# Mixture-of-experts stage on one core: eight weight slots in place of six, and loops over experts written out four times

## Chip, cores and metric

The kernel runs on one core of a Trainium2 chip. The metric is the device time of one execution in microseconds (us): the median of three runs for the kernel before, and of runs on the same chip where kernels are compared.

## The reference, cut to what matters

Three blocks run one after the other on a sequence of 256 tokens with 1,024 features, all in float32: a convolution and gating block that ends in a mixture of experts, a retention and recurrent-unit block, and a linear-attention and state-space block. The change lies in the mixture of experts: 32 experts, each token goes to four of them.

```python
def _moe(h, w_router, b_router, w_gu, b_gu, w_dn, b_dn):
    logits = (xt @ w_router + b_router).astype(jnp.float32)
    top_logits, top_idx = lax.top_k(logits, TOP_K)
    top_w = jax.nn.softmax(top_logits, axis=-1)
    ...
    def expert_block(args):
        tok, e = args
        xb = xt_pad[tok]
        gate, up = jnp.split(xb @ w_gu[e] + b_gu[e], 2, axis=-1)
        gate = jnp.minimum(gate, SWIGLU_LIMIT)
        up = jnp.clip(up, -SWIGLU_LIMIT, SWIGLU_LIMIT)
        act = (up + 1) * (gate * jax.nn.sigmoid(SWIGLU_ALPHA * gate))
        return act @ w_dn[e] + b_dn[e]
```

Per expert, `w_gu` is 1,024 x 2,048 and `w_dn` 1,024 x 1,024: 12.6 MB in float32.

## The kernel before

Each engine has its own program, written out by hand in order, and the engines meet at semaphores. No scheduler moves anything.

**Weights.** SP's queue loads every weight matrix in chunks of 2 MB (128 partitions x 16 KB) into a ring `W` of six slots (`RING`, L27). A chunk's landing adds 16 to `w_landed[slot]`; TensorE (PE) waits for it before its first use and adds 1 to `chunk_done` after the last use, and SP issues the load of chunk n once chunk n-6 is done (L365, L366). 30 chunks are used ahead of the experts; each expert takes six, four of `w_gu` and two of `w_dn`, so that chunk j of every expert lies in slot j. The experts' loads stand in a hardware loop of SP over 32 experts (L347 to L359).

**One expert.** The main block takes up to 64 tokens. On PE (function `expert` of the tensor engine's program, L835 to L883) it is: the bias matmuls L838, 32 matmuls of gate and up with a chunk's landing waited for at every second `k` (L845), the gathering of the next expert's rows (L759), transposes of the activation and of the next rows (L856, L766), 16 matmuls of the down projection (L867), a transpose (L772) and the scatter into the four PSUM banks of the result (L879). VectorE (DVE) does the clipping and the product (L1697 to L1703), ScalarE (ACT) the sigmoid and copies. A float32 matmul that isn't a transpose shows in the trace as two matmuls and two weight loads.

**Extra blocks.** An expert with more than 64 tokens does one extra block for each further 32 tokens, ahead of its main block (function `extras`, L826 to L832, and `extra_block`, L779 to L824). PE, DVE and ACT each read from the table `TABI` how many there are (two `value_load`s, L827 and L828) and branch over the extra block's code if there are none (`pe.If`, L829).

**The loop.** PE, DVE and ACT run experts 0 to 30 in a hardware loop that holds one expert's code, and expert 31 from a second copy behind it. On PE:

```python
with pe.Fori(0, NE - 1) as e:        # L888
    expert(e, False)
expert(NE - 1, True)
```

**On-chip memory.** `BIG` holds ten tiles of 2,048 columns (8 KB of a partition each, `ROW`), used over and over. While the experts run, the rows `H2` lie in tile 0, `H2T` (used by the router alone) in tile 1, small tiles of the experts in parts of tiles 1, 3 and 5 to 7 (`XR`, `ACTV`, `XRX`, `XETX`, `SCX` in tile 1; `GX`, `GWX`, `ACTTX`, `YEX`, `ZW` in tile 3), the gate and up biases `BGU` in tile 4, the down biases `BDN` in tile 7, the gain `MA` in tile 9.

Of the kernel before, what the change touches and what calls it, by code (L numbers as in the profile page):

```python
# [21 lines left out]
T = 256  # L22
# [4 lines left out]
RING = 6  # L27
NV = 2
# [129 lines left out]
def build(nc, A, out):  # L158
# [20 lines left out]
    with ExitStack() as ctx:  # L179
# [49 lines left out]
        w_landed = [sem(f"w_landed{i}") for i in range(RING)]  # L229
# [14 lines left out]


# [93 lines left out]
        def _(sp):  # L339
# [5 lines left out]
            for name, kind, chunks in units:  # L345
                if kind == "moe":
                    with sp.Fori(0, NE) as e:  # L347
                        gu = A["w_gu"][0, bass.ds(e, 1)].rearrange("e (k p) n -> p (e k) n", p=P)
                        dn = A["w_dn"][0, bass.ds(e, 1)].rearrange("e (k p) n -> p (e k) n", p=P)
                        for j in range(6):  # L350

                            sp.wait_ge(chunk_done, e * 6 + (pre + j - RING + 1))
                            flat_w = W[:, j].rearrange("p k n -> p (k n)")
                            if j < 4:
                                sp.dma_start(flat_w.rearrange("p (a n) -> p a n", a=2), gu[:, 2 * j:2 * j + 2, :]) \
                                    .then_inc(w_landed[j], 16)
                            else:
                                sp.dma_start(flat_w.rearrange("p (a n) -> p a n", a=4), dn[:, 4 * (j - 4):4 * (j - 3), :]) \
                                    .then_inc(w_landed[j], 16)  # L359
# [26 lines left out]
        BGU = BIG[0:2 * NE, 4 * ROW:4 * ROW + D]  # L386
# [6 lines left out]
        SELB = BIG[0:2 * NE, E5 + 1920:E5 + 1920 + BLK]  # L393

        XR, ACTV = BIG[:, ROW:ROW + 512], BIG[:, ROW + 1024:ROW + 1536]
        XRX, XETX = BIG[:, ROW + 512:ROW + 768], BIG[:, ROW + 768:ROW + 1024].rearrange("p (k s) -> p k s", k=KT)
        SCX = BIG[:, ROW + 1536:ROW + 1792]
        GX = BIG[:, 3 * ROW:3 * ROW + 64].rearrange("p (t s) -> p t s", t=TT)
        GWX = BIG[:, 3 * ROW + 128:3 * ROW + 384].rearrange("p (t s) -> p t s", t=TT)
        ACTTX = BIG[:, 3 * ROW + 512:3 * ROW + 768].rearrange("p (k s) -> p k s", k=KT)  # L400
        YEX = BIG[:, 3 * ROW + 1024:3 * ROW + 1280]
        ZW = BIG[:, 3 * ROW + 1536:3 * ROW + 1664]
# [4 lines left out]
        def gu_w(k):  # L407
            return W[:, k // 2].rearrange("p k n -> p (k n)").rearrange("p (a n) -> p a n", a=2)[:, k % 2, :]
# [160 lines left out]
        def _(pe):  # L569
# [205 lines left out]
            def landed(e, j):  # L775
                pe.wait_ge(w_landed[j], e * 16 + 16 * (pre // RING + 1))
# [1343 lines left out]
```

## Time and profile before

| | us |
|---|---|
| median of three runs | 2657.14 (2654.07 to 2665.64) |
| the profiled execution | 2659.79 |
| its span | 2658.0 |
| PE busy | 2259.1 (85%) |
| DVE busy | 878.8 (33%) |
| ACT busy | 462.4 (17%) |
| POOL busy | 213.5 (8%) |

All times inside the execution count from the start of the span. The experts' stage runs from about 424 us, ahead of expert 0's first matmul, to about 1490 us. A row of a timeline or of a line's list names the source line, the engine and the operation; PEld is PE's weight load, PEldq is PE's sequencer, which branches, waits and sets registers, SPq is the queue of the loads. The DMA queues q8 and q14 are of the kind "instruction": they fetch the engines' programs. The half-speed clock of PE shows as 0.50 in the column of the granted clock.

### The profile page before, as it was taken

Reading aid. Unit: us, or ns where it says so; the run is one execution under the profiler, and the core shown is the slowest. Engines: PE = TensorE matmul, PEld = TensorE weight load, DVE = VectorE, ACT = ScalarE, POOL = GpSimd, SP = SyncE. Lnnn points to the kernel's source line nnn. Section 1 sums busy time; section 2 is a strip of 40 time slices with the busy share of each in tenths; the row PEclk is TensorE's granted clock in tenths of the full one; section 3 lists DMA queues with packets and bytes.
Section 4 is the critical chain, followed back from the end, with each engine's and each line's share of the span. In section 5 each row is a group of like instructions: output and inputs, shape, how many; then the busy total and the mean of one; then the engine's idle time right before and its main releaser. Section 6 shows DMA issues by size and latency. Waiting matters only on the chain.

```text
span 2658.0 us, 29317 instructions
## 1 busy us (share of the span) xinstructions
PE 2259.1 (85%) x11201; PEld 1152.0 (43%) x11202; DVE 878.8 (33%) x1884; ACT 462.4 (17%) x857; POOL 213.5 (8%) x206
## 2 busy tenths in 40 slices
PE   5999867899999989998898599879998955655988
PEld 4744443433333333333433374436445832222873
DVE  1397142222212112222121323221203059999011
ACT  1011110111111111111110112202111045544000
POOL 0000000000000000000000000000010036566000
PEclk8999888999999999999999799999999976666999
DMA  9553474499999989998789644232353410000130
GB/s 350 176 190 140 161 285 187 196 417 418 418 417 418 418 339 418 418 418 339 291 335 417 233 158 155 98 131 102 126 162 131 159 64 0 0 0 0 67 123 16
DMA packets 158859, 591.14 MB, mean 222 GB/s; under 512 B 5339, under 2 KB 6943, under 8 KB 125903
## 3 DMA queue, kind: packets, MB, share of 16 engines
q1 hardware_dynamic: 152496, 573.08, 55.1%
q0 software_dynamic: 4416, 16.40, 2.0%
q10 hardware_dynamic: 1887, 0.81, 0.1%
q8 instruction: 43, 0.70, 0.1%
q14 instruction: 17, 0.14, 0.0%
HBM read 589.23 MB, written 1.05 MB: 222 GB/s over the span
## 4 chain that ended last, share of the span: by engine, by line
PE 67%; issue 11%; DMA 5%; DVE 5%; POOL 5%; ACT 3%; POOLq 2%; DVEq 2%; ACTq 0%; SPq 0%
PE PS L595 22%; PE PS L845 16%; PE PS L583 9%; PE PS L867 8%; DMA W<-in_w_gu 3%; PE PS L879 2%; DMA W<-in_w_dn 2%; POOL BIG L540 2%; POOLq L550 2%; POOL BIG L551 1%; PE PS L640 1%; PE PS L838 1%; PE PS L802 1%; POOL BIG L539 1%; DVE BIG L1703 1%
## 5 line engine op out<-in xcount | busy, mean ns | idle before, releaser
L595 PE MATMUL PS<-W,BIG 128*128 128x512 f32 x1344 | 590.3, 601 | 14.1 <-DVE BIG L2088 10.7
L845 PE MATMUL PS<-W,BIG 128*64 128x512 f32 x2048 | 451.2, 598 | 3.4 <-DMA W<-in_w_gu 3.4
L595 PEld LDWEIGHTS PS<-W,BIG 128*128 128x128 f32 x1344 | 258.3, 193 | 336.5 <-issue 319.9
L583 PE MATMUL PS<-BIG,W 128*128 128x256 f32 x1664 | 363.0, 381 | 3.3 <-ACT BIG L333 2.1
L583 PEld LDWEIGHTS PS<-BIG,W 128*128 128x128 f32 x1664 | 317.2, 191 | 49.3 <-ACT BIG L333 3.1
L845 PEld LDWEIGHTS PS<-W,BIG 128*64 128x64 f32 x2048 | 144.7, 138 | 309.3 <-issue 301.2
L867 PE MATMUL PS<-W,BIG 128*64 128x512 f32 x1024 | 229.2, 601 | 8.4 <-ACT BIG L1229 8.4
L1697 DVE TENSOR_SCALAR BIG<-PS 128x512 f32<-128x512 f32 (+1 forms) x38 | 24.7, 649 | 426.1 <-PE PS L845 379.8
L867 PEld LDWEIGHTS PS<-W,BIG 128*64 128x64 f32 x1024 | 71.1, 138 | 146.2 <-issue 128.8
L640 PE MATMUL PS<-K,BIG 128*128 128x128 f32 (+2 forms) x209 | 42.4, 376 | 86.8 <-DVEq L1753 22.7
L1061 PE MATMUL PS<-TAB,CTW 128*32 128x256 f32 x128 | 34.2, 634 | 92.0 <-DVE BIG L2069 91.7
L1225 ACT ACTIVATE BIG<-BIG 128x512 f32<-128x512 f32 x32 | 20.2, 631 | 492.1 <-DVE BIG L1697 492.1
L1692 DVE COPY BIG<-PS 128x256 f32<-128x256 f32 x32 | 13.6, 425 | 253.8 <-PE PS L879 253.8
L1507 DVE SCALAR_TENSOR_TENSOR BIG<-BIG,PC 128x255 f32<-128x255 f32 (+29 forms) x240 | 93.9, 466 | 3.2 <-issue 1.2
L2040 DVE SCALAR_TENSOR_TENSOR BIG<-K,BIG 128x256 f32<-128x256 f32 x64 | 58.6, 957 | 100.2 <-ACT BIG L1391 100.2
L493 POOL DMA_DIRECT2D V<-in_norm_in_g x1 | 0.5, 536 | 1125.2 <-DVE X L1522 1125.2
L640 PEld LDWEIGHTS PS<-K,BIG 128*128 128x128 f32 (+2 forms) x209 | 34.1, 194 | 97.5 <-issue 26.4
L879 PE MATMUL PS<-BIG 64*128 64x256 f32 x512 | 63.9, 387 | 13.8 <-ACT BIG L1232 13.8
L1061 PE MATMUL PS<-BIG,CTW 128*32 128x256 f32 x256 | 65.1, 606 | 0.0
L1861 DVE TENSOR_TENSOR X<-X,PS 128x1024 f32<-128x1024 f32 x6 | 7.3, 1220 | 171.9 <-PE PS L595 171.9
L879 PEld LDWEIGHTS PS<-BIG 64*128 64x128 f32 x512 | 52.0, 186 | 21.1 <-issue 21.1
L759 PE MATMUL PS<-BIG 128*64 128x512 f32 x256 | 60.4, 592 | 0.0
(422 smaller groups left out, 2114.9 us busy)
## 6 DMA issues: line engine op xcount, KB each, us to landing
W<-in_w_gu SPq DMA_DIRECT2D x128, 2048.0 KB, 14.2
W<-in_w_dn SPq DMA_DIRECT2D x64, 2048.0 KB, 15.7
W<-in_w_in SPq DMA_DIRECT2D x24, 2048.0 KB, 8.6
W<-in_w_mod SPq DMA_DIRECT2D x12, 2048.0 KB, 10.2
W<-in_gla_w_in SPq DMA_DIRECT2D x10, 2048.0 KB, 7.9
W<-in_s_w_in SPq DMA_DIRECT2D x8, 2048.0 KB, 8.9
W<-in_s_w_glu SPq DMA_DIRECT2D x8, 2048.0 KB, 8.0
W<-in_w_out SPq DMA_DIRECT2D x6, 2048.0 KB, 7.8
```

What stands on the lines that cost most here:

```text
L540: pool.tensor_tensor(JC, JC, IS, ALU.subtract).then_inc(ev("s5_sums"), 1)
L550: pool.drain()
L583: ins = pe.matmul(ps[:, m // 2, (m % 2) * T:(m % 2 + 1) * T], slot(c0 + i)[:, k, m * P:(m + 1) * P], lhs(i * KT + k), start=i + k == 0, st ...
L595: ins = pe.matmul(ps[:, t, :], lhs(i * KT + k)[:, t * P:(t + 1) * P], w[:, k, :], start=i + k == 0, stop=last_chunk and k == KT - 1)
L640: ins = pe.transpose(PS[0:c, 4 + n % 2, j * P:j * P + r], a, ident[0:r, 0:r])
L759: ins = pe.matmul(PS[hh[h], 3, :], G[:, t, :], H2[:, t, h * CH:(h + 1) * CH], start=t == 0, stop=t == TT - 1, skip_group_check=True)
L845: ins = pe.matmul(PS[hh[h], g, :], XET[:, k, :], gu_w(k)[:, g * D + h * CH:g * D + (h + 1) * CH], start=False, stop=k == KT - 1, skip_grou ...
L867: ins = pe.matmul(PS[hh[h], 2, :], ACTT[:, k, :], dn_w(k)[:, h * CH:(h + 1) * CH], start=k == 0, stop=k == KT - 1, skip_group_check=True)
L879: ins = pe.matmul(PS[:, 4 + q, t * T:(t + 1) * T], SC[r, t * P:(t + 1) * P], YE[r, (q % 2) * T:(q % 2 + 1) * T], start=False, stop=False, ...
L1061: ins = pe.matmul(PS[32 * q:32 * q + 32, 6 + par, 0:T], CTW[par][:, w_, q].rearrange("p b i -> p (b i)"), r_[hb][:, j, :], start=m == 0, s ...
L1507: ins = dve.scalar_tensor_tensor(cv[:, k, lag:], ya[:, k, 0:T - lag], pcol(r), cv[:, k, lag:], ALU.mult, ALU.add)
L2040: ins = dve.scalar_tensor_tensor(ANG[:, j, :], iota_t, TC[par][:, 0, 2 * hb + j:2 * hb + j + 1], RND[:, j, :], ALU.mult, ALU.subtract)
```

## The change

It has four parts.

- **Ring.** While the experts run, the ring has eight slots (`MRING`). Slots 6 and 7 are tiles 1-2 and 3-4 of `BIG`. Ahead of the experts and behind them it has six, and the first six chunks behind the experts go to slots 0 to 5, each once the chunk eight before it is done. The first loads into slots 6 and 7 wait for the router's matmuls and for the first residual.
- **Loops.** Chunk j of expert e now lies in slot (6e + j) mod 8, which repeats every four experts. PE's loop holds four experts' code and makes 7 passes (experts 0 to 27); experts 28 to 31 are written out behind it. SP's loop holds four experts' loads and makes 7 passes, behind four experts written out. The loops of DVE and ACT hold one expert as before.
- **Small tiles.** What lay in tiles 1, 3 and 4 moves to unused columns of tiles 8 and 9; `BGU` and `SELB` move to partitions 64 to 127, `BGU` into the columns of `BDN`.
- **Semaphores.** Four events of ahead of the experts become one that counts to four.

```diff
+MRING, LOOP = 8, 4
...
+        post = pre + 6 * NE
+
+        def slot_landed(eng, n):
+            before = n // RING if n < post else pre // RING + 6 * NE // MRING + (n - post) // RING
+            eng.wait_ge(w_landed[n % RING], 16 * (before + 1))
+
+        def moe_slot(i):
+            return W[:, i].rearrange("p k n -> p (k n)") if i < RING else BIG[:, (2 * (i - RING) + 1) * ROW:(2 * (i - RING) + 3) * ROW]
...
-                    with sp.Fori(0, NE) as e:
+                    def expert_chunks(e, r, begins):
...
                         for j in range(6):
-                            sp.wait_ge(chunk_done, e * 6 + (pre + j - RING + 1))
+                            m = 6 * r + j
+                            if begins and m < RING:
+                                sp.wait_ge(chunk_done, pre + m - RING + 1)
+                            elif begins and m < MRING:
+                                sp.wait_ge(ev("logits_done"), 1)
+                                sp.wait_ge(ev("x1_ready"), 1)
                             else:
+                                sp.wait_ge(chunk_done, e * 6 + (pre + j - MRING + 1))
+                            a, rows = (2, gu[:, 2 * j:2 * j + 2, :]) if j < 4 else (4, dn[:, 4 * (j - 4):4 * (j - 3), :])
+                            sp.dma_start(moe_slot(m % MRING).rearrange("p (a n) -> p a n", a=a), rows) \
+                                .then_inc(w_landed[m % MRING], 16)
+
+                    for r in range(LOOP):
+                        expert_chunks(r, r, True)
+                    with sp.Fori(1, NE // LOOP) as i:
+                        for r in range(LOOP):
+                            expert_chunks(i * LOOP + r, r, False)
...
-                    if n >= RING:
+                    if post <= n < post + RING:
+                        sp.wait_ge(chunk_done, post - MRING + (n - post) + 1)
+                    elif n >= RING:
                         sp.wait_ge(chunk_done, n - RING + 1)
...
-            def landed(e, j):
-                pe.wait_ge(w_landed[j], e * 16 + 16 * (pre // RING + 1))
+            def landed(i, r, j):
+                m = 6 * r + j
+                before = (pre // RING if m % MRING < RING else 0) + m // MRING + 1
+                pe.wait_ge(w_landed[m % MRING], i * (16 * 6 * LOOP // MRING) + 16 * before)
...
-            def expert(e, last):
-                extras(e)
+            def expert(i, r, last):
+                e = i * LOOP + r
+                extras(e, i, r)
...
-            with pe.Fori(0, NE - 1) as e:
-                expert(e, False)
-            expert(NE - 1, True)
+            with pe.Fori(0, NE // LOOP - 1) as i:
+                for r in range(LOOP):
+                    expert(i, r, False)
+            for r in range(LOOP):
+                expert(NE // LOOP - 1, r, r == LOOP - 1)
...
-        BGU = BIG[0:2 * NE, 4 * ROW:4 * ROW + D]
+        BGU = BIG[2 * NE:4 * NE, 7 * ROW:7 * ROW + D]
...
-        XR, ACTV = BIG[:, ROW:ROW + 512], BIG[:, ROW + 1024:ROW + 1536]
+        E8, E9 = 8 * ROW + T, 9 * ROW + D
+        XR, ACTV = BIG[:, E8:E8 + 512], BIG[:, E8 + 1024:E8 + 1536]
...
-            act.activation(row(VV), row(VV), ACT.Gelu).then_inc(ev("v_gelu"), 1)
+            act.activation(row(VV), row(VV), ACT.Gelu).then_inc(ev("branch_active"), 1)
```

How PE's instructions stand. Before, from the scatter that ends the loop's one expert (L879), over the loop's back branch (L888), to the branch over the extra block's code (L829) and the first rows of that code, in expert 31's copy:

```order
L879 MATMUL PS<-BIG 128x256 x8
L888 REGISTER_ALU
L888 COMPARE_AND_BRANCH
L827 TENSOR_LOAD BIG
L827 ISA x2
L828 TENSOR_LOAD BIG
L828 ISA x2
L829 REGISTER_ALU
L829 COMPARE_AND_BRANCH
L830 UNCONDITIONAL_BRANCH
L780 REGISTER_ALU
L783 MATMUL PS<-BIG 32x256 x8
```

After, from the scatter that ends the first of the four experts in the loop (now L905) to the same place in the second:

```order
L905 MATMUL PS<-BIG 128x256 x8
L852 ISA
L852 TENSOR_LOAD BIG
L852 ISA x2
L853 ISA
L853 TENSOR_LOAD BIG
L853 ISA x2
L854 REGISTER_ALU
L854 COMPARE_AND_BRANCH
L855 UNCONDITIONAL_BRANCH
L805 ISA
L808 MATMUL PS<-BIG 32x256 x8
```

The back branch is gone between these two, and the branch over the extra block (now L854) stands in eight copies in place of two. In PE's program one expert is 126 matmuls of extra block (16 of gather and bias, 4 transposes, 64, 2 transposes, 32, 8 of scatter) and then 74 of main block; the loop holds 200 before and 800 now, and the copies behind it 190 before and 790 now, since the last expert prepares no next one.

SP's queue, before, from the last load ahead of the experts into its loop:

```order
L366 DMA W<-in_w_mod 128x8x512 [waits chunk_done] x6
L347 UNCONDITIONAL_BRANCH
L347 ISA
L355 ISA [waits chunk_done]
L355 DMA W<-in_w_gu 128x2x2048
L352 REGISTER_ALU
L355 ISA [waits chunk_done]
L355 DMA W<-in_w_gu 128x2x2048
L352 REGISTER_ALU
```

and now, from the same load through the four experts written out:

```order
L387 DMA W<-in_w_mod 128x8x512 [waits chunk_done] x6
L371 DMA W<-in_w_gu 128x2x2048 [waits chunk_done] x4
L371 DMA W<-in_w_dn 128x4x1024 [waits chunk_done] x2
L371 DMA BIG<-in_w_gu 128x2x2048 [waits x1_ready,logits_done] x2
L371 DMA W<-in_w_gu 128x2x2048 [waits chunk_done] x2
L371 DMA W<-in_w_dn 128x4x1024 [waits chunk_done] x2
L371 DMA W<-in_w_gu 128x2x2048 [waits chunk_done] x2
L371 DMA BIG<-in_w_gu 128x2x2048 [waits chunk_done] x2
L371 DMA W<-in_w_dn 128x4x1024 [waits chunk_done] x2
L371 DMA W<-in_w_gu 128x2x2048 [waits chunk_done] x4
L371 DMA BIG<-in_w_dn 128x4x1024 [waits chunk_done] x2
L376 UNCONDITIONAL_BRANCH
```

The loads of experts 0 to 3 are no longer in the loop, and expert 1's first two go to `BIG` and wait for `x1_ready` and `logits_done`.

## Rows read from the trace of the kernel before

**Rows 1.** Page, top: span; busy us (share) xinstructions of PE and its weight loads.
```profile
span 2658.0 us, 29317 instructions
...
PE 2259.1 (85%) x11201; PEld 1152.0 (43%) x11202; DVE 878.8 (33%) x1884; ACT 462.4 (17%) x857; POOL 213.5 (8%) x206
```

**Rows 2.** Windows: stretch, us, busy of each engine (xinstructions), PE clock, DMA share, GB/s.
```profile
640.00:670.00 30.00, 28.51 (x150) 10.51 (x144) 6.42 (x20) 3.71 (x5) 0.00 (x0) 1.00 1.02 418
725.60:754.30 28.70, 27.23 (x138) 10.17 (x138) 6.40 (x21) 3.68 (x5) 0.00 (x0) 1.00 1.02 418
1271.25:1289.00 17.75, 14.53 (x246) 8.20 (x246) 3.51 (x12) 2.85 (x5) 0.00 (x0) 1.00 0.44 176
```

**Rows 3.** Timeline of SP's queue: start us, us, the loads it issues.
```profile
433.95 13.14 SPq L355 DMA_DIRECT2D W<-in_w_gu  x4
...
701.80 13.15 SPq L355 DMA_DIRECT2D W<-in_w_gu  x4
...
730.53 13.14 SPq L355 DMA_DIRECT2D W<-in_w_gu  x4
...
905.51 14.55 SPq L355 DMA_DIRECT2D W<-in_w_gu  x4
...
963.54 13.15 SPq L355 DMA_DIRECT2D W<-in_w_gu  x4
...
1463.97 95.78 SPq L366 DMA_DIRECT2D W<-in_w_in  x9
```

**Rows 4.** Waits of PE, 424 to 1482 us: releaser, us in total, times, longest.
```profile
PE PS L838 <- issue: 20.3, 27, 5.8
...
PE PS L815 <- DMA W<-in_w_dn: 7.0, 3, 3.1
PE PS L802 <- DMA W<-in_w_gu: 5.4, 3, 3.0
...
PE PS L845 <- DMA W<-in_w_gu: 3.4, 3, 1.2
```

**Rows 5.** Branches L829 (all; to 430; from 1440 us), L888: duration ns min/median/max, starts.
```profile
L829 PEldq COMPARE_BRANCH  x32: 75/208/5972, 423.1 to 1450.0; - x32
...
L829 PEldq COMPARE_BRANCH  x1: 3318/3318/3318, 423.1 to 423.1; - x1
...
L829 PEldq COMPARE_BRANCH  x1: 5972/5972/5972, 1450.0 to 1450.0; - x1
...
L888 PEldq COMPARE_BRANCH  x31: 76/208/239, 455.6 to 1448.4; - x31
```

**Rows 6.** Timeline of PE: expert 9's start, then experts 30 to 31.
```profile
725.67 1.09 PE L838 MATMUL PS<-BIG 32*64 32x512 f32 x8 [0.38 <-issue]
726.69 13.95 PE L845 MATMUL PS<-W,BIG 128*64 128x512 f32 x64
...
1448.23 2.00 PE L879 MATMUL PS<-BIG 64*128 64x256 f32 x16 [0.42 <-ACT BIG L1232]
1456.00 1.99 PE L838 MATMUL PS<-BIG 32*64 32x512 f32 x8 [5.77 <-issue]
1457.92 16.31 PE L845 MATMUL PS<-W,BIG 128*64 128x512 f32 x64
```

**Rows 7.** Windows inside expert 31 (columns of rows 2).
```profile
1459.20:1462.60 3.40, 3.40 (x10) 0.95 (x8) 0.00 (x0) 0.00 (x0) 0.00 (x0) 0.50 0.99 396
1462.60:1466.00 3.40, 3.40 (x18) 1.08 (x16) 0.00 (x0) 0.00 (x0) 0.00 (x0) 0.98 0.33 80
```

**Rows 8.** DMA queues (packets, MB, share): whole; 423:427; 432.5:1449.9, all; 1449.9:1456.
```profile
q8 instruction: 43, 0.70, 0.1%
...
q8 instruction: 1, 0.02, 1.5%
...
q1 hardware_dynamic: 65264, 384.84, 92.4%
...
q8 instruction: 1, 0.02, 1.1%
```

More of the change, by code:

```diff
@@ L228, in build @@
         x_landed, const_landed, param_landed = sem("x_landed"), sem("const_landed"), sem("param_landed")
-        w_landed = [sem(f"w_landed{i}") for i in range(RING)]
+        w_landed = [sem(f"w_landed{i}") for i in range(MRING)]
         v_landed = [sem(f"v_landed{i}") for i in range(NV)]
@@ L405, in build, with gu_w, dn_w @@
         SC = BIG[:, E6 + 1536:E6 + 1792]
-        def gu_w(k):
-            return W[:, k // 2].rearrange("p k n -> p (k n)").rearrange("p (a n) -> p a n", a=2)[:, k % 2, :]
-        def dn_w(k):
-            return W[:, 4 + k // 4].rearrange("p k n -> p (k n)").rearrange("p (a n) -> p a n", a=4)[:, k % 4, :]
+        half_rows = [slice(g * NE, (g + 1) * NE) for g in range(2)]
+        def gu_w(r, k):
+            return moe_slot((6 * r + k // 2) % MRING).rearrange("p (a n) -> p a n", a=2)[:, k % 2, :]
+        def dn_w(r, k):
+            return moe_slot((6 * r + 4 + k // 4) % MRING).rearrange("p (a n) -> p a n", a=4)[:, k % 4, :]
         WR = BIG[:, E6 + 1792:E6 + 2048].rearrange("p (k e) -> p k e", k=KT)
@@ L749, in _ @@
             qq = [slice(XBLK * q, XBLK * (q + 1)) for q in range(4)]
-            half_rows = [slice(g * NE, (g + 1) * NE) for g in range(2)]
             def gather_rows(e, first):
@@ L1158, in _ @@
             act.wait_ge(ev("branch_raw"), 1)
-            act.activation(row(VV), row(VV), ACT.Gelu).then_inc(ev("v_gelu"), 1)
+            act.activation(row(VV), row(VV), ACT.Gelu).then_inc(ev("branch_active"), 1)
             act.wait_ge(ev("branch_raw"), 2)
-            act.activation(row(U), row(U), ACT.Gelu).then_inc(ev("u_gelu"), 1)
+            act.activation(row(U), row(U), ACT.Gelu).then_inc(ev("branch_active"), 1)
             act_std(act)
             act.wait_ge(ev("branch_raw"), 3)
-            act.activation(row(GA), row(GA), ACT.Sigmoid).then_inc(ev("ga_sig"), 1)
+            act.activation(row(GA), row(GA), ACT.Sigmoid).then_inc(ev("branch_active"), 1)
             act.wait_ge(ev("branch_raw"), 4)
-            act.activation(row(GB), row(GB), ACT.Sigmoid).then_inc(ev("gb_sig"), 1)
+            act.activation(row(GB), row(GB), ACT.Sigmoid).then_inc(ev("branch_active"), 1)
             copy_columns(act, "yb", col(HT))
@@ L1555, in _ @@
             at += 5
-            dve.wait_ge(ev("u_gelu"), 1)
+            dve.wait_ge(ev("branch_active"), 2)
             for j in range(2):
@@ L1683, in columns_of @@
             def columns_of(e):
-                dve.tensor_copy(SELB[0:NE], ident[0:NE, bass.ds(e, 1)].to_broadcast([NE, BLK]))
-                dve.tensor_copy(SELB[NE:2 * NE], ident[NE:2 * NE, bass.ds(e + NE, 1)].to_broadcast([NE, BLK]))
+                for g in range(2):
+                    own = ident[(2 + g) * NE:(3 + g) * NE, bass.ds(e + (2 + g) * NE, 1)]
+                    dve.tensor_copy(SELB[half_rows[g]], own.to_broadcast([NE, BLK]))
                 dve.wait_ge(ev("xr_turned"), e + 1)
```

56 lines of the change are left out of this document (25 added, 31 removed).

## The prediction

> **What bounds the kernel now.** I read the page first, then windows of the experts' stage, then SP's queue, PE's waits and what PE's sequencer does between experts. The page shows PE busy 85% of a span of 2658.0 us [rows 1]. That is a mean over stages, so the stage that the change touches is read by itself. In a window of it PE is busy 28.51 of 30 us at full clock and the DMA engines are full as well, at 418 GB/s [rows 2]. Which of them sets the pace shows in SP's queue: it starts one expert's loads per 28.72 us (701.80 to 730.53), PE's own period [rows 3]. An expert's 12.58 MB at 418 GB/s take 30.1 us, 1.4 us more. So the loads fall behind by 1.4 us per expert, the full ring hides that for some experts, and extra blocks give it back: one costs PE 17.9 us without needing new weights (1271.25 to 1289.00, and some 0.2 us around it) [rows 2].
>
> What the loads cost PE is found in two ways. PE's waits for a landing sum to 7.0 + 5.4 + 3.4 = 15.8 us [rows 4]. From expert 0's first freed chunk to expert 31's there are 1463.97 - 433.95 = 1030.0 us, where 31 periods and six extra blocks make 890.3 + 107.7 = 998.0; of the 32.0 us left the stretch from 905.51 to 963.54 holds 58.0 - 28.7 - 17.9 = 11.4 [rows 3], and expert 31's start holds another 8.7 (below). What is neither (some 2 us, of the first experts) leaves about 21 us at most for late weights.
>
> The other thing to see is the branch over the extra block's code, L829. It runs 32 times; its median is 208 ns, but the first takes 3,318 ns and the last 5,972 [rows 5]. These are the first passes through either copy of the code: the loop's and expert 31's. In both, one transfer of the instruction queue q8 falls inside the branch; between 432.5 and 1449.9 us, in 30 passes through the loop, the only queue with traffic is q1 [rows 8]. So a branch to code that isn't at hand waits for a fetch, and a loop whose code stays at hand fetches nothing, as its back branch L888 at 208 ns says too [rows 5]. The 5,972 ns show in full: PE stands still for 5.77 us ahead of L838, where 0.38 is usual [rows 6].
>
> **How much code stays at hand.** Main block: 138 matmuls and 138 weight loads; extra block: 246 and 246 [rows 2]. One expert's code is thus 768 such instructions, and the loop's grows from 768 to 3,072. Executed are 22,403 [rows 1]; 32 main and 6 extra blocks are 11,784 of them, of which the program holds 1,536, so at most 12,155 instructions went through 43 fetches [rows 8], at most 283 in each. The loop before spans at least 2.7 fetches and stays at hand; the new one spans at least 10.9. No row says where between these two the room ends; that the new loop needs four times what is shown is my reason to forecast that it doesn't stay at hand. The Trainium skill bears on this: "Runtime: NRT & Kernel Launch", section "Instruction fetch mechanics", gives TensorE room for 2,048 instructions, refilled first in, first out in blocks of 256. By that the old loop fits and the new one pushes its own start out before it comes back to it. The same section says that only two blocks are held, and that a taken branch out of them stalls. By that the old loop would have stalled in every pass; the trace differs, with 208 ns as the median [rows 5], and the measurement decides. It also advises to unroll fully where possible, which speaks for this change; by that advice the time would be that of rival 2.
>
> **The change part by part**, against the profiled execution, 2659.8 us (2.7 above the median of the runs).
>
> *Forward branches.* Experts 2, 16, 25, 26 and 27 have extra blocks and don't branch; 27 do, and two of them are paid for already. If the new loop doesn't stay at hand, each of the 27 goes to code last run four experts ago or never. 25 new stalls. Low end: 3.32 - 0.21 = 3.1 us, the first one, taken while no load was in flight (SP's next one is at 433.95) [rows 3, 5]. High end: expert 31's, with full DMA engines: 5.77 - 0.38 = 5.39 us of standing still, and then PE runs at half clock (1.2 for 2.4 GHz) until about 1462.6 [rows 7], so that L838 takes 1.99 for 1.09 us and L845 16.31 for 13.95 [rows 6]: 5.39 + 0.90 + 2.36 = 8.7 us. The new ones start from full clock and with a freed chunk in flight, nearer the high end; but with PE slower the loads need only some 80% of the time, so I take 7.5. 25 x 7.5 = 188 us.
>
> *Back branches.* Six are taken, to the start of the loop. They stand ahead of the scatter's last 1.9 us on PE (L879 runs 2.00 us, its instructions already handed over), which cover a part: low 3.3 - 0.2 - 1.9 = 1.2; high 8.7, if the forward branch just behind starts from a colder clock. I take 4 each: 24 us.
>
> *Ring.* Two chunks more are 10 us of loads ahead. With a period of 36 us in place of 28.7 no load is late even with the old ring, so the 16 to 21 us of late weights go either way: -20. Stalls taken, what is late next is again code, not weights.
>
> *Costed at nothing.* First loads into slots 6 and 7: SP waits for `logits_done`, behind which only chunks 8 and on are queued, and these need expert 0 to have freed a chunk, at 433.95 us [rows 3]. The first chunks behind the experts come two chunks earlier; PE needs them only after DVE's closing norms. A wait per chunk with its own register value in place of one per expert: a handful of register instructions of PE's sequencer, under the matmuls already handed over; if that cover were gone, under 0.1 us each. Small tiles, `BGU` on other partitions, the merged semaphore (same writer, same order): same instructions, same sizes. DVE's, ACT's loops: unchanged.
>
> Sum: 2659.8 + 188 + 24 - 20 = 2852, so 2849 where the runs have their median of 2657.1. I say **2850 us**. This case's own range: 25 x 3.1 + 6 x 1.2 - 21 = +64 to 31 x 8.7 - 16 = +254, thus 2721 to 2911.
>
> **Rivals.**
>
> 1. *The stall is paid at first passes alone.* PE keeps the whole loop of four. Then new stalls are those of experts 1 and 3 in the first pass and 28, 29 and 30 behind the loop: 5, at 3.1 to 8.7. With 8 each, 40 - 20 = +20; ends 5 x 3.1 - 20 = -5 and 5 x 8.7 - 16 = +28: 2652 to 2685 against the median, likely 2677. For: the only two stalls seen are first passes. Against: room for 11 fetches' worth of code, four times what is shown.
>
> 2. *Faster: code is fetched ahead in time.* A main block runs for 27 us, a fetch takes some 3 to 6. If the sequencer runs the fetches far enough ahead to have the branch's target when it gets there, written-out code stalls only where it does now, at a loop's entry and exit, and what is left is the ring. 10 us more of loads ahead cover seven more experts at 1.4 us of falling behind, which leaves a few us in the stretch ahead of 963.54 [rows 3]: -17 to -21, so 2636 to 2640, likely 2638. It decides if a target two fetches ahead is at hand. Against: the last stall, 5,972 ns, came after 1,000 us without one fetch [rows 5, 8], time enough to run ahead. For: nothing else in the rows, since both branches seen are also the first of their kind after an entry or an exit, so that one may doubt what a third in a row would do.
>
> 3. *Worse than my sum*: after a back branch several fetches must come one by one, or PE stays at half clock for much of each expert. Half clock doubles what a main block's 27 us do; 10 us lost per stall to it in place of 3 would give 7 x 31 = 217 more, about 3070.
>
> **How the numbers follow.** My case 0.68, rival 1 0.17, rival 2 0.12, rival 3 0.03. The range 2665 to 2911 takes in my case's whole own range (2721 to 2911) and most of rival 1; outside are rival 2 and tails, about 0.15 to 0.2. Half a percent, 13 us, is about what a measurement of this kernel can tell from no change. Slower by more: my case, rival 3 and half of rival 1, 0.80. Faster by more: rival 2, 0.12. Within: the rest of rival 1, 0.08.
>
> **What would show it.** Right: the branch over the extra block takes 3 to 6 us in nearly all of its 27 taken runs, the back branch likewise; q8 shows 110 to 150 transfers in place of 43 (six more passes at 11 or more, and the longer program), most of them while the experts run; waits for W landings of PE near zero; ahead of the bias matmuls (now L864) over 100 us of idle time in total; expert periods of 33 to 38 us; a granted clock below 1.00 at each expert's start. Wrong: a median of 208 ns at the branch with the stalls in the first pass only (rival 1) or hardly anywhere (rival 2), and some 60 transfers on q8. The times behind the experts should be the same in any case.

## The result, and the profile after

The changed kernel takes 2919.06 us (median of 4 runs, 2917.68 to 2924.59), the kernel before 2658.6 beside it: ratio 1.098, 95% interval 1.095 to 1.101. That is 260 us slower. I had said 2850 with a range to 2911; the time lies 8 us above the range.

The page's top answers to [rows 1]. Three groups of matmuls follow it; their columns are busy us, mean ns of one | idle time ahead and what ended it:

```profile
span 2917.4 us, 29141 instructions
...
PE 2336.3 (80%) x11201; PEld 1165.8 (40%) x11202; DVE 881.9 (30%) x1884; ACT 462.5 (16%) x857; POOL 213.7 (7%) x206
...
q8 instruction: 148, 2.42, 0.4%
...
L871 PE MATMUL PS<-W,BIG 128*64 128x512 f32 x1536 | 369.7, 641 | 0.0
...
L864 PE MATMUL PS<-BIG 32*64 32x512 f32 x256 | 68.7, 1009 | 211.3 <-issue 211.3
...
L871 PE MATMUL PS<-BIG 128*64 128x512 f32 x512 | 127.7, 657 | 0.0
```

In the kernel before, the two groups of L871 were one:

```profile
L845 PE MATMUL PS<-W,BIG 128*64 128x512 f32 x2048 | 451.2, 598 | 3.4 <-DMA W<-in_w_gu 3.4
```

The same work was done (x11201 both times), yet PE is busy 77 us longer, 46 of them in these 2,048 matmuls, and q8, the queue that brings code, has 148 transfers in place of 43 [rows 8]. The branches over the extra block's code (now L854) and back to the loop's start (L914), min/median/max in ns, answer to [rows 5]:

```profile
L854 PEldq COMPARE_BRANCH  x32: 80/6050/7704, 423.0 to 1712.0; - x32
...
L914 PEldq COMPARE_BRANCH  x7: 77/7459/7683, 595.0 to 1598.5; - x7
```

Both medians were 208 ns. PE's waits from 424 to 1740 us, against [rows 4]: the standstill ahead of the first bias matmul is up from 20.3 to 211.3 us, and no wait for a landing of W is left.

```profile
PE PS L864 <- issue: 211.3, 32, 12.8
PE PS L882 <- DVE BIG L1732: 16.0, 32, 2.2
PE PS L905 <- ACT BIG L1260: 13.0, 31, 0.4
...
PE PS L808 <- issue: 6.6, 1, 6.6
```

The timeline of PE shows three kinds of stall, at the starts of experts 4, 5 and 6 (start us, us, engine line op, xcount, idle before):

```profile
594.81 2.00 PE L905 MATMUL PS<-BIG 64*128 64x256 f32 x16 [0.41 <-ACT BIG L1260]
608.33 1.98 PE L864 MATMUL PS<-BIG 32*64 32x512 f32 x8 [11.52 <-issue]
610.24 15.05 PE L871 MATMUL PS<-W,BIG 128*64 128x512 f32 x64
...
636.67 2.00 PE L905 MATMUL PS<-BIG 64*128 64x256 f32 x16 [0.42 <-ACT BIG L1260]
644.43 1.99 PE L864 MATMUL PS<-BIG 32*64 32x512 f32 x8 [5.77 <-issue]
...
673.49 2.00 PE L905 MATMUL PS<-BIG 64*128 64x256 f32 x16 [0.42 <-ACT BIG L1260]
681.14 1.98 PE L864 MATMUL PS<-BIG 32*64 32x512 f32 x6 [5.66 <-issue]
686.30 1.96 PE L864 MATMUL PS<-BIG 32*64 32x512 f32 x2 [3.18 <-issue]
```

Expert 5 is the plain case: one skip, 5.77 us of standstill, as expert 31 had before [rows 6]. Expert 4 starts a pass: the branch back and the skip come one behind the other, 11.52 us. Expert 6 stands still once more, 3.18 us, after six of its eight bias matmuls (four of the program, each shown as two); this repeats in the third expert of each full pass without an extra block (683.1, 843.4, 1004.0, 1181.4, 1341.8 us). The DMA queues' share of that stretch, 682.8 to 686.6 us, holds a fetch of code:

```profile
q8 instruction: 1, 0.02, 1.8%
```

While PE stands still for expert 5, from 638.4 to 644.4 us, the queue of the loads fills the DMA engines:

```profile
q1 hardware_dynamic: 321, 2.50, 100.1%
```

Behind a standstill PE runs at half clock, as windows of expert 5 show (stretch, us, busy of each engine, PE clock, DMA share, GB/s):

```profile
644.40:648.00 3.60, 3.57 (x12) 0.84 (x14) 0.00 (x0) 0.00 (x0) 0.00 (x0) 0.50 0.77 316
648.00:651.00 3.00, 3.00 (x12) 0.99 (x10) 0.00 (x0) 0.00 (x0) 0.00 (x0) 0.66 0.01 5
650.50:653.00 2.50, 2.50 (x16) 0.77 (x12) 0.00 (x0) 0.00 (x0) 0.00 (x0) 1.00 0.02 7
```

**Where the 260 us are.** One window over the experts' stage, of the changed kernel:

```profile
424.00:1760.00 1336.00, 1051.58 (x5878) 391.55 (x5878) 232.84 (x704) 141.48 (x194) 0.00 (x0) 0.89 0.75 300
```

and of the kernel before:

```profile
424.00:1498.00 1074.00, 972.77 (x5878) 376.66 (x5878) 230.02 (x705) 141.46 (x194) 0.00 (x0) 0.98 0.92 375
```

The stage is 262 us longer for the same 5,878 matmuls: 79 us (1051.6 - 972.8) are the same matmuls at a slower clock, 183 are idle. The idle part is 191.0 more ahead of L864 and 6.6 ahead of L808, less the 15.8 of late weights that are gone: 182. From the last scatter to the end both kernels take nearly the same, 1167.5 us before and 1164.4 after.

By experts, from one first bias matmul to the next: 28.7 us before. After, 36.1 to 37.6 with a skip alone, 41.7 to 43.5 in the third expert of a pass, 42.9 to 44.0 in the one that ends with a branch back.

### The profile page after: what moved, and what is told of

It reads as the page before. It is cut to its first block, busy times and chain, and to the rows that moved or that the text cites. A ratio compares the mean times of both kernels' runs of the same rounds, so it can differ in the third digit from the quotient of the medians.

```text
span 2917.4 us, 29141 instructions
## 1 busy us (share of the span) xinstructions
PE 2336.3 (80%) x11201; PEld 1165.8 (40%) x11202; DVE 881.9 (30%) x1884; ACT 462.5 (16%) x857; POOL 213.7 (7%) x206
## 4 chain that ended last, share of the span: by engine, by line
PE 67%; issue 17%; DVE 5%; POOL 4%; ACT 3%; DVEq 2%; POOLq 2%; DMA 1%; ACTq 0%; SPq 0%
PE PS L619 20%; PE PS L871 17%; PE PS L607 9%; PE PS L893 8%; PE PS L864 2%; PE PS L905 2%; POOL BIG L564 2%; PE PS L827 1%; POOLq L574 1%; POOL BIG L575 1%; PE PS L664 1%; PE PS L840 1%; POOL BIG L563 1%; DVE BIG L1732 1%; DVE BIG L1728 1%
## 5 line engine op out<-in xcount | busy, mean ns | idle before, releaser
L871 PE MATMUL PS<-W,BIG 128*64 128x512 f32 x1536 | 369.7, 641 | 0.0
L864 PE MATMUL PS<-BIG 32*64 32x512 f32 x256 | 68.7, 1009 | 211.3 <-issue 211.3
L871 PEld LDWEIGHTS PS<-W,BIG 128*64 128x64 f32 x1536 | 114.6, 149 | 268.1 <-issue 268.1
L893 PE MATMUL PS<-W,BIG 128*64 128x512 f32 x768 | 170.1, 595 | 6.5 <-ACT BIG L1257 6.5
L871 PE MATMUL PS<-BIG 128*64 128x512 f32 x512 | 127.7, 657 | 0.0
L864 PEld LDWEIGHTS PS<-BIG 32*64 32x64 f32 x256 | 10.6, 189 | 232.0 <-issue 232.0
L893 PEld LDWEIGHTS PS<-W,BIG 128*64 128x64 f32 x768 | 53.6, 137 | 107.6 <-issue 99.3
L871 PEld LDWEIGHTS PS<-BIG 128*64 128x64 f32 x512 | 39.1, 152 | 92.3 <-issue 92.3
L905 PE MATMUL PS<-BIG 64*128 64x256 f32 x512 | 63.9, 387 | 13.8 <-ACT BIG L1260 13.8
```

Of the source, the lines that this page charges most:

```text
L864: pe.matmul(PS[hh[h], g, :], SELB[half_rows[g], :], BGU[half_rows[g], h * CH:(h + 1) * CH], start=True, stop=False, skip_group_check=True)
L871: ins = pe.matmul(PS[hh[h], g, :], XET[:, k, :], gu_w(r, k)[:, g * D + h * CH:g * D + (h + 1) * CH], start=False, stop=k == KT - 1, skip_g ...
L893: ins = pe.matmul(PS[hh[h], 2, :], ACTT[:, k, :], dn_w(r, k)[:, h * CH:(h + 1) * CH], start=k == 0, stop=k == KT - 1, skip_group_check=True)
L905: ins = pe.matmul(PS[:, 4 + q, t * T:(t + 1) * T], SC[r, t * P:(t + 1) * P], YE[r, (q % 2) * T:(q % 2 + 1) * T], start=False, stop=False, ...
```

## The experiments

Ratios are against the kernel before, timed beside each; brackets are 95% intervals. "Stage" is from expert 0's first bias matmul to the last scatter in the profile.

| run | PE loop | skipped / whole loop, instructions | median us | ratio | stage us |
|---|---|---|---|---|---|
| before | 1 expert | 501 / 794 | 2658.4 to 2662.9 | 1 | 1064 |
| the change | 4 | 501 / 3172 | 2919.1 | 1.098 | 1327 |
| u4_ring6 | 4 | 501 / 3170 | 2917.8 | 1.096 [1.094, 1.098] | 1316 |
| u3_ring6 | 3 | 501 / 2378 | 2947.8 | 1.108 [1.106, 1.109] | 1345 |
| u2_ring6 | 2 | 501 / 1586 | 2682.2 | 1.008 [1.006, 1.009] | 1085 |
| ring8_u2 | 2 | 502 / 1590 | 2684.4 | 1.008 [1.007, 1.009] | 1086 |
| skip_short | 4 | 214 / 2024 | 2669.5 | 1.004 [1.003, 1.005] | 1073 |
| skip_short_8 | 8 | 214 / 4046 | 2628.2 | 0.986 [0.984, 0.989] | 1033 |
| skip_mid | 4 | 358 / 2600 | 2764.7 | 1.038 [1.036, 1.040] | 1170 |
| no_extra_u4 | 4 | 0 / 1127 | 2535.5 | 0.953 [0.951, 0.954] | 944 |
| no_extra_u1 | 1 | 0 / 284 | 2551.7 | 0.958 [0.956, 0.960] | 955 |
| pad64 | 4 | 501 / 3172 | 2923.6 (one run) | | 1326 |
| pad128 | 4 | 501 / 3172 | 2898.7 (one run) | | 1301 |
| last_in_loop | 1 | 501 / 802 | 2650.2 | 0.997 [0.996, 0.999] | 1054 |
| u2_last_in | 2 | 501 / 1593 | 2657.5 | 1.000 [0.998, 1.001] | 1059 |
| ring8_u2_last_in | 2 | 502 / 1597 | 2660.5 | 1.000 [0.999, 1.002] | 1058 |

The instructions are those of TensorE's program as built: the matmuls and weight loads of [rows 2] with the register, branch and wait instructions around them, labels of branch targets left out; skips within one loop differ by up to one. The three shortened kernels (skip_short, skip_short_8, skip_mid) and the two without extra blocks do less work, so only comparisons among them, and their stalls, are read. The kernel before is given with the range of its medians beside these runs.

### How many experts a loop may hold (u4_ring6, u3_ring6, u2_ring6)

The edit to the kernel before; ring, tiles, SP, ACT and DVE stay:

```diff
-            with pe.Fori(0, NE - 1) as e:
-                expert(e, False)
-            expert(NE - 1, True)
+            with pe.Fori(0, 7) as i:
+                for r in range(4):
+                    expert(i * 4 + r, False)
+            for e in range(28, NE):
+                expert(e, e == NE - 1)
```

With 10 passes of 3, and 15 of 2, two experts are written out.

> The kernel before (ring of six, small tiles where they were) with one edit: TensorE's loop over experts holds four experts (7 passes) and four are written out behind it. Theory (the code of four experts is more than TensorE keeps, so that each skip over the extra block's code and each branch back fetches anew): about 2919 us as with the whole change, 2905 to 2940 (up to 20 us more, as the late-weight waits that the ring of eight took away may show again beside the stalls, or less if the stalls cover them); 25 to 27 forward skips of 4.8 to 7.7 us and six branches back of 6 to 7.7 us. Rival 1 (the ring of eight or the moved tiles are what costs): 2650 to 2680 us, branches of 0.2 us behind the first pass. Rival 2 (half of it each): near 2790 us.

> The kernel before with TensorE's loop holding three experts (10 passes) and two written out behind it: the code of three experts is between that of two and of four. Theory, with the room that the Trainium skill gives for TensorE's code (page Runtime: NRT & Kernel Launch, section Instruction fetch mechanics: 2,048 instructions), of which three experts are about 2,350 instructions: every skip stalls, 27 x 8.9 us, and nine branches back at 8 to 10 us, together 240 + 80: 2930 to 2990 us, taken 2960, above the kernel of four, since it has more branches back. Rival (the room is larger than three experts' code): 2665 to 2690 us, all skips of passes 2 to 10 at 0.2 us.

> The kernel before with TensorE's loop holding two experts (15 passes) and two written out behind it. Theory (the room decides: two experts are half the code of four and stay): stalls only where code is met for the first time, i.e. up to 5 skips of 3.3 to 7.5 us (experts 0, 1, 30, 31), all others 0.2 us; time 2658 us plus 6 to 25, taken 2672. Rival 1 (any unrolled loop stalls at its skips, whatever its size): 2850 us or more. Rival 2 (the stalls hang on the way from a skip to its target, which is as long here as with four): as rival 1.

Measured 2917.8, 2947.8 and 2682.2 us. The unrolling of TensorE's loop alone makes the loss: u4_ring6 is 255 us above the kernel before beside it, the full change 260, and the intervals of the two ratios overlap. PE's wait ahead of the bias matmuls of u4_ring6 (L838 there) is that of the change:

```profile
PE PS L838 <- issue: 206.8, 32, 12.8
```

Three experts are slower than four, as ten passes have nine branches back in place of six, and as eight experts in place of five stand still a second time (below). With two the branches are short again, but for first passes. The branches of u2_ring6:

```profile
L829 PEldq COMPARE_BRANCH  x32: 68/208/7669, 424.8 to 1475.4; - x32
...
L888 PEldq COMPARE_BRANCH  x15: 76/208/223, 494.7 to 1431.8; - x15
```

and those of u3_ring6:

```profile
L829 PEldq COMPARE_BRANCH  x32: 74/6004/6997, 423.8 to 1734.5; - x32
...
L888 PEldq COMPARE_BRANCH  x10: 79/6079/7400, 558.4 to 1695.7; - x10
```

So a loop of some 1,600 instructions stays at hand and one of 2,378 doesn't. The Trainium skill, "Runtime: NRT & Kernel Launch", section "Instruction fetch mechanics", has TensorE's room at 2,048 instructions, filled in blocks of 256. These two runs agree, since 2,048 lies between them; skip_short below, with 2,024, doesn't stay, which agrees only if whole blocks count (see pad64 and pad128).

### Is the ring worth anything (ring8_u2, no_extra_u1, no_extra_u4)

ring8_u2 is the change with a period of two experts; its core:

```diff
+        def at_slot(r, j):
+            return 6 + j if r % 2 and j < 2 else j
...
-                            m = 6 * r + j
+                            m = at_slot(r, j)
```

> The change with a period of two experts in place of four: eight chunk buffers, of which the odd experts use the two new ones for their first two chunks and the even experts the old ones, chunks 3 to 6 of each expert keep their one buffer; TensorE's loop holds two experts, small tiles share columns as in the change. Theory (the ring itself is worth 20 us and unrolling by two costs only first-pass stalls): 20 us below the ring-of-six kernel of two experts, 2645 to 2660 us, taken 2650; no wait for a late weight chunk in the experts' stage. Rival 1 (the ring of eight gives nothing, since TensorE's own work fills the period): equal to the kernel of two experts with six buffers. Rival 2 (a two-expert period loops over too much code as well): 2850 us or more.

Measured 2684.4 us beside 2682.2 of the ring of six: rival 1, the ring gives nothing. The no_extra kernels take the line `extras(...)` out of the three engines' loops, from the change and from the kernel before.

> The changed kernel with the extra blocks and the branches around them left out on TensorE, ScalarE and VectorE (the extra blocks of experts 2, 16, 25, 26 and 27 aren't computed): the loop of four experts is about 1,130 instructions. Theory: no stall but at the first pass; the loads of the weights or TensorE's own work set the period. Expected within 15 us of the next run, the kernel before without its extra blocks, and 10 to 25 us below it if the ring of eight is worth what it was taken for. Rival (unrolling by four costs by itself): 100 us or more above it.

> The kernel before with the extra blocks and the branches around them left out on the three engines (those of experts 2, 16, 25, 26 and 27 aren't computed). Theory: 2658 us less the extra blocks, each 10 to 25 us where it isn't hidden: 2520 to 2620 us, and 10 to 25 us above the changed kernel without extra blocks, as the ring of six still waits for late weights. Rival (ring gives nothing): equal to it.

Measured 2535.5 and 2551.7: without extra blocks the ring (with the unrolling) is 16 us faster. Not all of that can be the ring's: in the two profiles 7 us lie ahead of expert 0's first matmul (426.2 against 419.4 us), where the same matmuls ran at another clock, and 11 in the stage. PE's waits of no_extra_u1, stage up to 1480 us:

```profile
PE PS L844 <- DMA W<-in_w_gu: 32.2, 25, 1.3
```

and of no_extra_u4:

```profile
PE PS L870 <- DMA W<-in_w_gu: 17.7, 15, 1.3
...
PE PS L870 <- DMA BIG<-in_w_gu: 6.6, 5, 1.3
```

Without extra blocks an expert takes 28.3 us while the loads are ahead and 30.1 once they aren't. With the ring of six the period reaches 30.1 at expert 9, with eight at expert 14: a lead of two more chunks, used up once. The late weights are 32.2 against 24.3 us, 8 less. With extra blocks each gives the lead back anyway, and both rings reach the next with few late chunks (below, ring8_u2_last_in).

### What makes a branch stall (skip_short, skip_short_8, skip_mid)

```diff
                 for k in range(KT):
                     if k % 2 == 0:
                         landed(i, r, k // 2)
+                    if 0 < k < KT - 1:
+                        continue
```

The same stands in the down products. The kernels leave these steps of the extra blocks out. skip_short_8 has also `MRING, LOOP = 8, 8`, and skip_mid has `if 3 < k < KT - 1`.

> The changed kernel with the code of an extra block shortened on TensorE: of the eight k-steps of its gate/up products and of its down products the first and the last alone are left (72 matmuls fewer; the other six k-steps of the extra blocks are left out, so these blocks compute part of their sum). The skipped code is then under half as long, and four experts' code with it about 1,980 instructions in place of 3,190. The work left out is 6 x 72 matmuls of 256 columns at 0.2 to 0.3 us: some 100 us of TensorE in the five experts that have extra blocks (in part hidden under the weights' transfer of those experts), the same in both theories. Theory (what a skip leaps over, or the whole loop's size, makes the stalls): the 27 skips fall to 0.2 us from pass 2 on and the branches back too, if the room is really 2,048 instructions; time 2919 less 240 to 270 for the stalls less 20 to 100 for the work left out, 2550 to 2660 us. Rival (a skip stalls in an unrolled loop however short it is): 2820 to 2900 us.

> The same shortened extra blocks (six of eight k-steps of the extra blocks' products left out), with the loops unrolled by eight experts in place of four, three passes and eight written out: about 3,960 instructions in the loop, twice the room of the page Runtime: NRT & Kernel Launch, while each skip leaps over 212 instructions alone. Theory A (in a loop that doesn't stay, a skip stalls when its target lies beyond the code fetched ahead, and a short one doesn't): the skips stay under 1 us, two branches back stall at 6 to 8 us each and cost 8 to 10, so 15 to 25 us above the run with the short skips and four experts a pass. Theory B (in a loop that doesn't stay, every taken branch stalls, however short): 27 skips at 5 to 7 us, so 200 us or more above it.

Measured 2669.5 us, above the 2550 to 2660 expected, and 2628.2 us. The loop of skip_short is 2,024 instructions (the expectation had 1,980), and it didn't stay: six starts behind a branch back show 6.4 to 10.3 us of standstill. So the upper bound of what stays moves from 2,378 to 2,024. But the skips in the same loop cost next to nothing, except the five directly behind a branch back, at 3.9 to 4.1 us. The branches of skip_short and of skip_short_8:

```profile
L858 PEldq COMPARE_BRANCH  x32: 74/338/4111, 420.1 to 1464.3; - x32
...
L858 PEldq COMPARE_BRANCH  x32: 77/332/3991, 428.3 to 1432.6; - x32
```

PE's timeline of skip_short, the starts of experts 4 and 5:

```profile
562.86 2.00 PE L909 MATMUL PS<-BIG 64*128 64x256 f32 x16 [0.41 <-ACT BIG L1264]
575.15 1.98 PE L868 MATMUL PS<-BIG 32*64 32x512 f32 x8 [10.30 <-issue]
...
603.75 2.00 PE L909 MATMUL PS<-BIG 64*128 64x256 f32 x16 [0.42 <-ACT BIG L1264]
605.90 1.09 PE L868 MATMUL PS<-BIG 32*64 32x512 f32 x8
```

Unrolled by eight, with a loop of twice the size, there are two branches back in place of six; the four fewer are worth the 41 us between the two runs, 10 each. My expectation had the order of the two runs wrong, as it took skip_short's loop to stay; theory A holds for the skips, theory B falls.

> The changed kernel with an extra block's code shortened less: five of the eight k-steps of its gate/up and of its down products are kept (three k-steps of the extra blocks' products are left out). A skip leaps over 356 instructions, between the 212 that never stalled and the 500 that always did. Theory (one block of 256 is fetched ahead of the one that runs; a skip stalls when it lands beyond it): a skip of 1.4 blocks stalls or not by where in its block it starts, so some of the four experts of a pass stall in every pass (some 4 in 10 of the skips, 5 to 7 us) and the others never (under 1 us). Rival (the length alone decides, with a bound between 212 and 500 instructions): all of them or none.

Measured: starts of experts in turn stall and don't. Experts 4, 6, 8, 10, 12 and so on stand still (11.6, 5.8, 11.7, 5.9, 11.8 us), experts 5, 7, 9, 11 don't. PE's timeline of skip_mid, experts 4, 5 and 6:

```profile
580.19 2.00 PE L909 MATMUL PS<-BIG 64*128 64x256 f32 x16 [0.41 <-ACT BIG L1264]
593.78 1.98 PE L868 MATMUL PS<-BIG 32*64 32x512 f32 x8 [11.59 <-issue]
...
623.57 2.00 PE L909 MATMUL PS<-BIG 64*128 64x256 f32 x16 [0.42 <-ACT BIG L1264]
625.79 1.09 PE L868 MATMUL PS<-BIG 32*64 32x512 f32 x8 [0.22 <-issue]
...
652.14 2.00 PE L909 MATMUL PS<-BIG 64*128 64x256 f32 x16 [0.42 <-ACT BIG L1264]
659.92 1.98 PE L868 MATMUL PS<-BIG 32*64 32x512 f32 x8 [5.78 <-issue]
```

Equal skips, half of them stalling, each always the same way: not the length but the place where the skip lands decides. The rival falls. In the Trainium skill's "Runtime: NRT & Kernel Launch", section "Instruction fetch mechanics", code comes in blocks of 256 instructions. Skips of 214 instructions that don't stall, of 358 that stall in every second expert, and of 501 that stalled in each of 27 runs are what one such block fetched ahead would give; the next section fixes where the blocks lie and holds this against each skip.

### The second standstill (pad64, pad128)

```diff
+            for _ in range(64):
+                pe.wait_ge(const_landed, 16)
             gather_rows(0, True)
```

> The changed kernel with 64 waits that are already met put on TensorE ahead of the experts' loop, which moves the loop's code by 64 instructions and nothing else. In the changed kernel the third expert of each full pass stands still a second time, 2.9 to 3.2 us behind its first bias matmul (683.1, 843.4, 1004.0, 1181.4, 1341.8 us). Theory (that expert's skip lands at the end of a fetched block, and the next block is then waited for): the second standstill leaves the third expert, or comes at another matmul; another expert of each pass may get one. The time falls by up to 25 us (5 x 5) or stays. Rival (it belongs to the third expert for another reason, its chunks lie in the two new slots): the same five standstills of 3 us at the same matmul.

> The same with 128 such waits. Theory: as with 64, the standstill inside an expert goes to another place or another expert; over 0, 64 and 128 at least two of the three have different experts with it. Rival: the same five standstills at the same place.

Two such waits share one instruction in TensorE's program, so the code moves by 32 and 64 instructions and not by the 64 and 128 of the expectations.

Measured 2923.6 and 2898.7 us, one run each, where four runs of the change lie in 2917.7 to 2924.6. With 64 waits (32 instructions) ahead the standstill leaves the third expert and comes in the second of each pass (653.6, 813.9, 971.6, 1145.2, 1305.0 us, and once at expert 1); with 128 waits there is none. The start of expert 5 in pad64:

```profile
651.67 1.96 PE L864 MATMUL PS<-BIG 32*64 32x512 f32 x3 [5.92 <-issue]
656.83 1.97 PE L864 MATMUL PS<-BIG 32*64 32x512 f32 x5 [3.19 <-issue]
```

It is where the code lies that makes it. The new slots of the ring have no part in it: u4_ring6, with six, has it in the same experts, and u2_ring6 has it in expert 30:

```profile
1439.42 1.98 PE L838 MATMUL PS<-BIG 32*64 32x512 f32 x7 [5.82 <-issue]
1445.10 1.01 PE L838 MATMUL PS<-BIG 32*64 32x512 f32 x1 [3.70 <-issue]
```

By the difference of pad128 to the change, five of them cost 20 us.

The place can be counted in TensorE's program. In the change, u4_ring6, u2_ring6 and ring8_u2 the second standstill comes at instruction 5,825 or 5,826, although the skip lands at 5,811, 5,814 or 5,815 and 5 to 7 of the eight bias matmuls run ahead of it; in pad64 it comes at 5,058, about 3 x 256 = 768 earlier. The whole program before is 11,079 instructions and q8 brought it in 43 transfers [rows 8], 258 each. So the code comes in blocks of 256, with bounds at 5,826 and every 256 from there. The stalled skips that land 6 to 15 instructions ahead of such a bound stand still a second time; those that land 31 or more ahead of one don't.

The bounds also answer for the skips of a loop that doesn't stay. If a skip stalls unless its target lies in its own block or in the next one, then skip_mid must stall at the first and third of its four experts in the loop and of the four behind it, and not at the second and fourth, and skips of 214 must never stall. The traces show it so (behind the loop of skip_mid experts 28 and 30 stall, 29 and 31 don't), and every skip of 501 in the change lands beyond the next block. There are two exceptions. Starts directly behind a branch back wait though the target is in the next block (3.9 to 4.1 us in skip_short), and so does the second expert of pad64 (5.9 us), whose branch stands three instructions behind a bound. In both the block ahead may not have had time to come; that reason is not shown. By the same bounds the loops of 1,586 to 1,597 instructions touch seven blocks and the 2,024 of skip_short nine, so that a room of seven or eight blocks fits all runs.

### A version faster than both (last_in_loop, u2_last_in, ring8_u2_last_in)

What is left to save of such stalls in the kernel before is, behind the first pass, that of the written-out last expert.

```diff
-                if not last:
+                with pe.If((NE - 1) - e > 0):
                     gather_rows(e + 1, False)
...
-            with pe.Fori(0, NE - 1) as e:
-                expert(e, False)
-            expert(NE - 1, True)
+            with pe.Fori(0, NE) as e:
+                expert(e)
```

> The kernel before (one expert a pass, ring of six) with TensorE's written-out last expert gone: all 32 run in the loop, and three branches leave the gather, the turn and the scatter of a next expert out in the last one. Theory (code met for the first time is all that is left to save): the last expert's skip of 5.8 us with its slow clock behind it goes, experts 30 and 31 take 29 to 30 us in place of 34.1 and 34.5, 8 to 11 us less; the three branches not taken cost 0.1 us each at most where TensorE's queue doesn't cover them, 0 to 9 us more. Together 2643 to 2660 us, taken 2650. Rival (each added branch holds TensorE up by 0.3 us or more): 2680 us and above.

> TensorE's loop of two experts on the ring of six, all 32 in the loop (the three branches in the second expert of a pass alone). Theory: the stalls of the written-out pair go (experts 30 and 31 took 43.7 and 30.9, expert 29 34.2), one stall at expert 1's first skip stays, and the even experts' 28.3 us against 28.7 save 5 us over the stage: 2650 to 2662 us, taken 2655. Rival (the loop of two doesn't quite stay either, and it is only the spread that hides it): above 2680 us.

> The same with the ring of eight chunks in a period of two experts and the small tiles sharing columns as in the change. Theory as it stands after the first runs (the weights come in 30.1 us an expert, TensorE needs 28.5, and each extra block gives the transfers a lead that either ring holds through the next experts): the ring is worth the few waits for late chunks alone, 0 to 5 us below the run with the ring of six. Rival (my forecast's 20 us): 15 us or more below it.

Measured 2650.2, 2657.5 and 2660.5 us. last_in_loop is faster than the kernel before by 0.3% (0.4 to 0.1), a small difference, and with it the fastest whole kernel here: experts 30 and 31 take 28.7 and 30.0 us in place of 34.1 and 34.5. Two experts a pass give no more, and the ring gives nothing on top (up to 5 us less was expected of it, 3 more were measured). PE's waits for landings of u2_last_in, up to 1480 us:

```profile
PE PS L803 <- DMA W<-in_w_gu: 6.8, 3, 3.0
PE PS L846 <- DMA W<-in_w_gu: 5.3, 5, 1.3
PE PS L816 <- DMA W<-in_w_dn: 3.5, 2, 2.6
```

and of ring8_u2_last_in:

```profile
PE PS L832 <- DMA W<-in_w_gu: 6.8, 3, 3.0
PE PS L845 <- DMA W<-in_w_dn: 5.6, 3, 2.6
PE PS L876 <- DMA W<-in_w_gu: 5.0, 4, 1.3
```

15.6 us against 17.4: the deeper ring leaves the late chunks as they were.

## Why the prediction was right and wrong

- **The loop of four doesn't stay at hand.** Right: medians of 6,050 and 7,459 ns. The reason given, that it needs four times what is shown, is now bracketed: some 1,600 instructions stay, 2,024 don't. Rival 1 (2677) would have needed the first passes alone to stall; rival 2 (2638) falls with the same rows.
- **Each of the 27 skips stalls.** Right here, but the reason was too wide: "goes to code last run four experts ago" isn't enough. skip_short has the same distance in time, and its skips don't stall but for those behind a branch back. What counts is that the skip lands beyond the code fetched ahead; rival 2's idea was right for skips half as long.
- **Forward branch, 7.5 us each.** Too low: 8.3 (36.1 to 37.6 us an expert, 37.0 on average, in place of 28.7), near the high end that I had, 8.7. The argument for less was that the loads need only some 80% of a slower expert's time, so that a fetch would meet less traffic. The time to spare lies elsewhere: after expert 0's, at each skip that doesn't follow a branch back the DMA engines are full (100.1% at expert 5's, above), as they were at expert 31's before. So these skips take 5.9 us and more, and none has the 3.3 us of expert 0's. 25 x 0.8 = 20 us of the miss.
- **Back branch, 4 us each.** Too low: standstills of 11.5 to 12.8 us in place of 5.8, so 6 to 7 more each, and the expert about 6.5 us longer than with the skip alone. Six of them at 6.5 are 15 us over the 24. The cover I took off, the scatter's 1.9 us, was counted twice. The branch back does run under it (from 594.98 us, the scatter from 594.81), but ahead of a skip the scatter covers the sequencer's two loads of the extra-block table (L852, L853). Behind a branch back these lie bare, 1.8 us from its end to the skip at 602.68. Rival 3's fetches that come one by one are what is seen here, one for the branch back and more for the skip behind it, but at 6.5 us more and not at its price.
- **A term that wasn't in the sum.** The second standstill in five experts: 3.2 us and the clock behind it, 41.7 to 43.5 us for 37, some 5 each by the periods, 20 to 25 us in all. Rival 3 named fetches one by one, but only behind a back branch; so it held neither this place nor this size. The range's upper end, 31 stalls of 8.7, knew of one stall per branch: this missing term and the next one, 27 us, are what carried the time over it.
- **Three skips** that follow the third expert's stood still for 7.2 to 7.6 us in place of 5.8 (877.2, 1037.9, 1215.3 us): 5 us. In each of them q8 brings two blocks, where it brings one in most of the others.
- **Ring, -20.** As a term beside the stalls right in sign and nearly in size (15.8 us of late weights gone), but not the ring's doing: u4_ring6 with six slots has no late weights either. As a gain of its own, in rivals 1 and 2, it was wrong: ring8_u2 and ring8_u2_last_in show none.
- **Costed at nothing.** Right: small tiles, `BGU`, the merged semaphore, SP's waits. u4_ring6 has none of them and loses the same within the intervals.

The sum with measured sizes: 25 x 8.3 + 6 x 6.5 + 22 + 5 - 16 = 258, against 260. The forecast of 192 missed 68, of which 66 have a place: 20 + 15 + 22 + 5, and 4 from the ring's term. The sizes hold for this kernel's skips; how the 8.3 splits for each between fetch and clock was read from windows of a few experts, and over the stage from idle 183 and slow clock 79 us.

Still open is why two blocks are fetched at some skips and one at most, and whether a loop of eight blocks, between some 1,600 and 2,024 instructions, stays.

## What to carry to other kernels

Count TensorE's instructions of a loop body, skipped code included, before unrolling it; a body that is refetched pays at every long skip and at every branch back (here 8.3 and 6.5 us), nearly a third of it (79 of 262 us) in slow clock that no wait shows. If a loop must be long, keep what a branch leaps over short (214 instructions cost next to nothing here, 501 cost the full price), and unroll far rather than a little, since three experts a pass were slower than four. Before a deeper ring is bought with such unrolling, ask whether the period is the loads' or the engine's, and what refills the lead now.

## What the runs showed that I had not expected

- Thirty-two and 64 instructions that do nothing, ahead of a loop, change where it stands still: with 64 of them (pad128, one run) the kernel takes 2898.7 us in place of 2919.
- A skip's cost goes by where it lands: of skips equally long, in skip_mid, one expert's takes 5.8 us of standstill and the next one's 0.22.
- Code that doesn't stay costs nothing where it is run straight on: skip_short_8 goes through a loop of 4,046 instructions at 28.4 to 28.6 us an expert where there is neither an extra block nor a branch back, while q8 brings code (65 transfers between 460 and 1450 us). That speaks for one part of the Trainium skill's advice in "Runtime: NRT & Kernel Launch", section "Instruction fetch mechanics", to unroll where one can; the change, with its long skips and 260 us, speaks against following it without a look at what is leapt over.
